# Two transformer blocks on one core: later modulation sums, spread remainders, another order of first loads

**Trace summary.** One profiled execution on the slowest core, in us unless ns is written; L12 is line 12 of the kernel. 1 busy time (PEld: TensorE's weight loads), 2 busy tenths in 40 slices (PEclk: granted clock), 3 DMA queues, 4 the chain that ended last, 5 costly groups with the idle time before them and its releaser, 6 DMA issues.

```text
span 2159.9 us, 24207 instructions
## 1 busy us (share of the span) xinstructions
PE 2026.9 (94%) x9913; PEld 1663.5 (77%) x9913; DVE 1037.0 (48%) x1388; ACT 698.2 (32%) x939; POOL 361.6 (17%) x283
## 2 busy tenths in 40 slices
PE   4999889999999999999999998998977899999988
PEld 3888768888877777688888887976766788888877
DVE  5657764554557454573232245446565422232243
ACT  2222322122233544342212232445532322222242
POOL 2302341001033210252100032001101201000120
PEclk8999989999999999999999996999978899999999
DMA  8554255565432221123233231421201132332230
GB/s 326 195 195 156 98 176 185 190 214 191 150 103 85 79 98 59 40 83 113 74 104 104 80 92 32 136 83 39 75 14 59 47 123 85 96 109 90 86 98 39
DMA packets 186096, 237.60 MB, mean 110 GB/s; under 512 B 8680, under 2 KB 167154, under 8 KB 185730
## 3 DMA queue, kind: packets, MB, share of 16 engines
q1 hardware_dynamic: 184240, 234.94, 32.9%
q10 hardware_dynamic: 1746, 1.11, 0.2%
HBM read 231.80 MB, written 4.24 MB: 109 GB/s over the span
## 4 chain that ended last, share of the span: by engine, by line
PE 49%; DVE 4%; issue 1%; ACT 1%; POOL 0%; DVEq 0%; POOLq 0%; ACTq 0%
PE bank L691 12%; PE bank L688 12%; PE bank L685 12%; PE bank L722 2%; PE bank L1180 1%; PE bank L1083 1%; PE bank L1112 1%; PE bank L1176 1%; PE bank L1116 1%; PE bank L1115 1%; PE bank L1103 0%; PE bank L729 0%; DVE w_lo L1767 0%; PE bank L1088 0%; DVE scratch L2374 0%
## 5 line engine op out<-in xcount | busy, mean ns | idle before, releaser
L1767 DVE TENSOR_TENSOR w_lo<-w_raw,w_hi 128x2048 fp32r<-128x2048 f32 (+2 forms) x170 | 367.7, 2163 | 514.6 <-ACT w_hi L1283 503.2
L685 PE MATMUL bank<-operand_hi,w_hi 128*128 128x512 f32 x1464 | 577.6, 395 | 14.1 <-issue 4.5
L691 PE MATMUL bank<-operand_lo,w_hi 128*128 128x512 f32 x1464 | 574.6, 393 | 1.0 <-DVE operand_lo L1837 0.6
L688 PE MATMUL bank<-operand_hi,w_lo 128*128 128x512 f32 x1464 | 574.7, 393 | 0.5 <-DVE w_lo L1767 0.5
L1283 ACT ACTIVATE w_hi<-w_raw 128x2048 fp32r<-128x2048 f32 (+2 forms) x170 | 297.4, 1749 | 290.8 <-PE bank L691 171.8
L685 PEld LDWEIGHTS bank<-operand_hi,w_hi 128*128 128x128 f32 x1464 | 278.1, 190 | 74.3 <-issue 11.0
L691 PEld LDWEIGHTS bank<-operand_lo,w_hi 128*128 128x128 f32 x1464 | 277.5, 190 | 61.3 <-POOL operand_lo L2481 1.8
L688 PEld LDWEIGHTS bank<-operand_hi,w_lo 128*128 128x128 f32 x1464 | 278.0, 190 | 58.3 <-DVE w_lo L1767 1.0
L688 PE MATMUL bank<-hidden_hi,w_lo 128*128 128x512 f32 x664 | 261.6, 394 | 12.2 <-DVE w_lo L1767 12.1
L685 PE MATMUL bank<-hidden_hi,w_hi 128*128 128x512 f32 x664 | 262.3, 395 | 0.5 <-ACT w_hi L1283 0.5
L691 PE MATMUL bank<-hidden_lo,w_hi 128*128 128x512 f32 x640 | 251.1, 392 | 0.0
(11 more groups left out here) (363 smaller groups left out, 2371.3 us busy)
## 6 DMA issues: line engine op xcount, KB each, us to landing
mod_raw<-in_w_ada_dram SPq DMA_DIRECT2D x42, 1024.0 KB, 5.8
w_raw<-in_ffn_w_gate_dram SPq DMA_DIRECT2D x22, 1024.0 KB, 5.4
w_raw<-in_ffn_w_up_dram SPq DMA_DIRECT2D x22, 1024.0 KB, 5.3
w_raw<-in_conv_w_in_dram SPq DMA_DIRECT2D x12, 1024.0 KB, 5.2
w_raw<-in_ffn_w_down_dram SPq DMA_DIRECT2D x16, 768.0 KB, 4.5
w_raw<-in_w_in_dram SPq DMA_DIRECT2D x12, 1024.0 KB, 5.4
w_raw<-in_w_gate_dram SPq DMA_DIRECT2D x11, 1024.0 KB, 5.3
w_raw<-in_w_up_dram SPq DMA_DIRECT2D x11, 1024.0 KB, 5.3
```

The source lines that it names most:

```text
L685: e.matmul(bank, wh[:, k, c], hi[k], start=first, stop=False)
L688: e.matmul(bank, wl[:, k, c], hi[k], start=False, stop=False)
L691: ins = e.matmul(bank, wh[:, k, c], lo[k], start=False, stop=stop and last)
L1767: e.tensor_tensor(w_lo[i % 2][:, 0:n], w_raw[i % 3][:, 0:n], w_hi[i % 2][:, 0:n].bitcast(F32), ALU.subtract).then_inc(*mark(lo_cut, "lo", i))
```

**Timings so far.**

| | us |
|---|---|
| median of 3 runs | 2161.09 (2159.89 to 2164.5) |
| the profiled execution, its own time | 2161.66 |
| its span in the profile | 2159.9 |
| TensorE matmul busy | 2026.9 (94%) |
| VectorE busy | 1037.0 (48%) |
| ScalarE busy | 698.2 (32%) |
| GpSimd busy | 361.6 (17%) |
| TensorE idle, waiting for `mod_acc` in `mod_sum`, 3 times | 20.6 |
| TensorE idle, waiting for `w_lo` in `product`, 7 times | 12.7 |
| TensorE idle ahead of its first instruction (small loads) | 18.9 |

**Task.**

```
def layer_norm(x, g, b):
    y = (xf - mu) * lax.rsqrt(var + LN_EPS) * g + b
def modulate(x, shift, scale):
    return x * (1.0 + scale[:, None, :]) + shift[:, None, :]
...
c_act = jax.nn.silu(c)
for l in range(DEPTH):                                  # DEPTH = 2
    sh1, sc1, g1, sh2, sc2, g2 = jnp.split(c_act @ w_ada[l] + b_ada[l], N_MOD, axis=-1)
    h = modulate(x, sh1, sc1)
    # l == 0: short_conv_mixer; l == 1: shared_kv (two more vectors) and forgetting_attention
    ...
    x = layer_norm(DEEPNORM_ALPHA * x + g1[:, None, :] * y, ln1_g[l], ln1_b[l])
    h = modulate(x, sh2, sc2)
    y = swiglu(h, w_gate, w_up, w_down)
    x = layer_norm(DEEPNORM_ALPHA * x + g2[:, None, :] * y, ln2_g[l], ln2_b[l])
```

**Modification.** The sum of a modulation vector stays where it was for numbers 2 to 4, and is issued two chunks later from number 5 on, on TensorE and VectorE alike. The remainders, which VectorE made in groups at tiles 3, 5 and 7 of the projection (four, two, two), are made in twos or threes behind `take` of each chunk from the middle of the projection on, and the last two after it. The first loads come in another order: six modulation steps, the first half of x, two steps, the first weight chunk, the second half of x, and only after x has landed the next two weight chunks. Loads no longer wait for the small ones. The first modulation sum stands ahead of the transposes of x and the second between its halves, the transposes use banks 2 to 5, ScalarE moves the second half of x between the first high parts, and products of `conv_c` don't wait for all of x.

```diff
+        summed_at = {4 * n + 4 + (2 if n >= 5 else 0): n for n in range(2, len(SEGS))}
...
-            for g in range(3):
+            def load_x(half):
+                c = slice(half * D // 2, (half + 1) * D // 2)
+                e.dma_start(xn[:, :, c], t["x"].rearrange("a (i p) d -> p (a i) d", p=P)[:, :, c]).then_inc(*mark(x_landed[half], "x", half))
+
+            for g in range(FIRST_STEPS - 2):
                 load_mod(g)
-            e.dma_start(xn, t["x"].rearrange("a (i p) d -> p (a i) d", p=P)).then_inc(*mark(x_landed, "x"))
-            for s in due(seen, ("small",)):
-                e.wait_ge(*s)
-            for g in range(3, FIRST_STEPS):
+            load_x(0)
+            for g in range(FIRST_STEPS - 2, FIRST_STEPS):
                 load_mod(g)
-            for i in range(3):
+            load_w(0)
+            load_x(1)
+            for s in due(seen, ("x", 1)):
+                e.wait_ge(*s)
+            for i in range(1, 3):
                 load_w(i)
...
             def take(i):
-                g = FIRST_STEPS + i
-                if g % 4 == 0 and 2 <= g // 4 - 1 < len(SEGS):
-                    mod_sum(g // 4 - 1)
+                if FIRST_STEPS + i in summed_at:
+                    mod_sum(summed_at[FIRST_STEPS + i])
...
+            mod_sum(0)
             for d in range(DT):
-                for s in due(seen, ("x",), ("x_moved", d - 4) if d >= 4 else None):
+                if d == DT // 2:
+                    mod_sum(1)
+                for s in due(seen, ("x", d // (DT // 2)), ("x_moved", d - 4) if d >= 4 else None):
                     e.wait_ge(*s)
                 for i in range(TT):
-                    ins = e.transpose(B[d % 4][:, i * P:(i + 1) * P], xn[:, i, d * P:(d + 1) * P], ident)
+                    ins = e.transpose(B[2 + d % 4][:, i * P:(i + 1) * P], xn[:, i, d * P:(d + 1) * P], ident)
                 ins.then_inc(*mark(turned_full, "x_turned", d))
-            mod_sum(0)
-            mod_sum(1)
...
-                if g % 4 == 0 and (g == 4 or 12 <= g <= STEPS):
-                    mod_add(g // 4 - 1)
+                if g in summed_at:
+                    mod_add(summed_at[g])
...
-                for i in range(0 if d == 3 else d - 1, d + 1) if d >= 3 and d % 2 and n < 3 else ():
+
+            def raw_lows(n, first, last):
+
+                for i in range(first, last):
                     for s in due(seen, ("raw", n, i), ("used", LAST_USE[n])):
...
                     take(i)
                     if c == 0 and n_ln is not None and n_ln < 3:
                         ln_columns(n_ln)
+                    if n_ln is not None and n_ln < 3 and c >= 2 * parts:
+                        done = (c - 2 * parts) * (2 if parts == 2 else 3)
+                        raw_lows(n_ln, min(done, SUMMED), min(done + (2 if parts == 2 else 3), SUMMED))
...
                 if n_ln is not None and n_ln < 3:
+                    raw_lows(n_ln, SUMMED, DT)
                     cut(where[name][-1] + 2)
...
-            for g in range(4):
+            for g in range(FIRST_STEPS - 1):
                 mod_step(g)
...
-            for g in range(4, FIRST_STEPS):
-                mod_step(g)
+            mod_add(0)
+            mod_step(FIRST_STEPS - 1)
             mod_add(1)
```

More of the change, by code:

```diff
@@ L137, in program @@
         signal = lambda name, by=1: marks.counter(ctx.enter_context(nc.semaphore(name)), by)
-        small_landed, c_landed, x_landed = (signal(n, 16) for n in ("small_landed", "c_landed", "x_landed"))
+        small_landed, c_landed = signal("small_landed", 16), signal("c_landed", 16)
+        x_landed = [signal(f"x_landed{i}", 16) for i in range(2)]
         pos_landed, p_landed, wf_landed = (signal(n, 16) for n in ("pos_landed", "p_landed", "wf_landed"))
@@ L600, in sync_program @@
             e.dma_start(c_act[:, :], t["c"].rearrange("a (p k) -> (a p) k", k=DT)).then_inc(*mark(c_landed, "c"))
-            for g in range(3):
+            def load_x(half):
+                c = slice(half * D // 2, (half + 1) * D // 2)
+                e.dma_start(xn[:, :, c], t["x"].rearrange("a (i p) d -> p (a i) d", p=P)[:, :, c]).then_inc(*mark(x_landed[half], "x", half))
+            for g in range(FIRST_STEPS - 2):
                 load_mod(g)
-            e.dma_start(xn, t["x"].rearrange("a (i p) d -> p (a i) d", p=P)).then_inc(*mark(x_landed, "x"))
-            for s in due(seen, ("small",)):
+            load_x(0)
+            for g in range(FIRST_STEPS - 2, FIRST_STEPS):
+                load_mod(g)
+            load_w(0)
+            load_x(1)
+            for s in due(seen, ("x", 1)):
                 e.wait_ge(*s)
-            for g in range(3, FIRST_STEPS):
-                load_mod(g)
-            for i in range(3):
+            for i in range(1, 3):
                 load_w(i)
@@ L659, in mod_sum @@
             def mod_sum(seg):
-                for s in due(seen, ("mod_used", 4 * seg + 3), ("mods", seg - 1) if seg else ("vecs",), ("small",)):
+                for s in due(seen, ("mod_used", 4 * seg + 3), ("mods", seg - 1) if seg else None, ("small",)):
                     e.wait_ge(*s)
@@ L838, in tensor_program @@
                     take(i)
-                    product(i, H_hi, H_lo, h0, l0_, before=[("x_moved", DT - 1)])
+                    product(i, H_hi, H_lo, h0, l0_, before=[("x_moved", DT - 1)] if name != "conv_c" else ())
             residual("conv_out", 1, G_hi, G_lo, lambda f: ("ghi", "conv", f), lambda f: ("glo", "conv", f), 0)
@@ L1377, in scalar_program, with x_move @@
                 e.dma_start(dst, src).then_inc(*mark(small_landed, "small"))
-            for d in range(DT):
+            def x_move(d):
                 for s in due(seen, ("x_turned", d)):
                     e.wait_ge(*s)
-                e.activation(X[d], B[d % 4][:, :], ACT.Copy).then_inc(*mark(act_moved, "x_moved", d))
+                e.activation(X[d], B[2 + d % 4][:, :], ACT.Copy).then_inc(*mark(act_moved, "x_moved", d))
+            sh, sh_event = mod_of("w_ada", 0, 0)
+            for d in range(DT // 2):
+                x_move(d)
             cut(0)
-            sh, sh_event = mod_of("w_ada", 0, 0)
             for d in range(DT):
+                if d < DT // 2:
+                    x_move(DT // 2 + d)
                 operand_hi(("h", "conv"), d, mod_c, sh, ("mod_c",), sh_event, ("x_moved", d))
```

**Predicted.** TensorE was taken to bound the kernel (2026.9 of 2159.9 us busy). Start 3.5 us, sums 10.5 us and remainders 11 us made 25 us, less 5 us given back later: 2141 us, range 2132 to 2151.

**Outcome.** The edit saved 1.1% of the run time.

The kernel after takes 2137.76 us (median of 4 runs, 2134.81 to 2142.22) against 2160.49 us (4 runs, 2158.56 to 2164.5) for the kernel before: 22.7 us less, a ratio of 0.9892 with a 95% interval of 0.9871 to 0.9913. The span of its profiled execution is 2133.9 us against 2159.9 us.

What follows compares the result with a forecast made beforehand.

Steps and rivals of the forecast that it cites:

- three kinds of wait: TensorE before about 960 us: waits for the first product's start, modulation sums' accumulators, and low parts held up by remainders.
- Start: Before the first product: modulation ready some 5 us sooner, second half of x still ahead; 3.5 us won.
- Sums: Accumulator waits at 233.9 and 302.7 us: first goes whole, about 4.8 us of second, slow clock; 10.5 us together.
- 2 us of slow clock: Slow stretch at the first accumulator wait, 3.82 us at 233.9 us: worth about 2 us.
- Remainders: Four in a row delay a low part: 5.1 us wait, about 2 us slow clock, 4 us elsewhere; 11 us together.
- The 4 us forecast at the other two norms: Same remainder pattern at the other two norms: waits of about 2 us each, so 4 us won.
- The 5 us taken off: Later steps: three remainders ahead of the last stream additions, 0.75 to 1.7 us each, delay the norm's sums; 5 us lost.
- The strongest way to end slower: VectorE's norm chain sets the pace, no wait shrinks; three 1.7 us remainders at two norms cost 10 us: about 2171 us.

**Why the prediction was right, and which terms were mis-sized.**

**The main cause of the 22.7 us.** Two of the fourteen modulation sums (numbers 5 and 6) stood ahead of chunks 16 and 20, at a place where TensorE reached them before VectorE had finished their accumulators: it stood still for 3.82 us and 8.54 us. Issued two chunks later, both find their accumulator ready. With sums 5 to 13 moved alone the kernel took 2145.93 us against 2162.37 us, 16.4 us less. With only sums 5 and 6 moved it was 16.1 us ahead at the fourth norm, against 16.7 us with all nine moved, and took 11.0 us less in whole runs. With the new start alone it took 4.6 us less, with the remainders spread alone 4.5 us less. These three parts add up to 25.5 us, against 22.7 us for all together; the difference lies within their intervals, as that of the moved sums alone reaches from 10 to 20 us.

**What was forecast.** A gain of 20 us, 2141 us, and the way of it: only TensorE's idle time counts, and three kinds of wait go. That held, and the three kinds of wait did go. The sizes were off in each of the three terms, and the errors went both ways, so a total only 3.2 us from the measured one is partly luck.

**Start: forecast 3.5 us, measured 4.6 us alone.** I expected the gain from the data, with the second half of x still ahead of the first product. The first product did start only 2.5 us earlier (39.61 us for 42.14 us). Yet an instruction of the first norm, on the third tile of the stream, started 5.96 us earlier than in the kernel before (201.88 us for 207.84 us). The term left out is what follows the start: the last transposes now end just where the product begins, there are no pauses between its first matmuls (1.2 us in the kernel before), and they reach full speed at 41.45 us instead of 50.50 us. Compared by the means of five traces with the old start and two with the new one, 2.4 us come from the earlier product and 2.9 us from the pauses and the clock. A run with matmuls on constants in front of the old start, which kept TensorE busy for 15.16 us, had the sum behind them at full speed, and yet its first chunk at half speed for over 7 us after three pauses of 1.36, 0.83 and 0.64 us.

**Sums: forecast 10.5 us, measured 16.4 us alone.** The step that was mis-sized most. It had 3.8 us for the first wait, 4.8 us of the second because the low part of chunk 20's weights would be the next limit, and 2 us of slow clock. The next limit was named rightly: VectorE ends that low part 43.7 us behind the first norm's reciprocal in the kernel before and 43.3 us behind it in the kernel after, and there TensorE's first product with it now starts at once, at 43.4 us instead of 52.4 us. What the sum left out is the work that stood between the end of the wait and that product. Sum 6 ran there at half speed in 3.57 us; two chunks later it takes 1.84 us. Sum 5 now runs in a stretch whose length VectorE sets, where it costs next to nothing. And the first eight matmuls of chunk 20 ran at half speed, which was quoted (0.61 over ten microseconds) and then not put into the sum; the chunk takes 10.3 us from that product on instead of 11.7 us. With the sums moved alone, 7.3 us were won up to the reciprocal, where 5.8 us were forecast, and 8.4 us behind it once sum 6 is paid, where 4.8 us were forecast: 15.7 us in all.

How much of that is clock depends on what is asked. With matmuls on constants filling most of both waits, and VectorE with no less to do, 7.1 us were won by chunk 20 and 4.1 us in a whole run: half speed behind the two waits did cost that. But with the sums moved, 13.6 of the 15.7 us are idle time of TensorE, where 8.6 us were forecast, and only about 2 us are less busy time, as new slow stretches came: one directly behind sum 5 at its new place, where it follows eight small matmuls of the norm, and one behind a wait of 1.96 us at which the kernel before had kept full clock. So the 2 us of slow clock in the forecast came out right in the balance, but by luck, as it had only the first wait's, and the half speed behind the new place of sum 5 (3.0 us in the kernel after) was not foreseen. The Trainium skill, "TensorE: Matmul & The Clock Gate", section "HAM oscillation — how this bites in real kernels", describes this pattern: matmuls that wait for data start the next burst cold. The trace agrees: the granted clock was 0.64 in the 3.2 us behind the first wait and 0.50 in the 3.4 us behind the second. It does not do so each time: behind the wait of 1.81 us that is left ahead of chunk 20's low part it stayed at 1.00.

**Remainders: forecast 11 us, measured 4.5 us alone.** This was too large. At the end of the first feed-forward part the wait of 5.14 us went as forecast and the stretch gave 5.0 us, not 7. With the remainders spread alone the reason is that 2.4 us of waiting for low parts remained there. In the kernel after only 0.7 us of such waits remain, but this stretch pays for sum 13, 1.84 us, which used to stand ahead of it (VectorE adds its bias at 596.17 us). The 4 us forecast at the other two norms came to 0 and 2.2 us. Less the 5 us taken off for these same remainders the forecast was 6 us, which is nearer to the 4.5 us. At the first norm the wait of 2.0 us for a low part did go, but VectorE was the limit one chunk later, so the time came back: with the remainders alone the wait for sum 5 grew from 3.8 us to 5.2 us, and in the kernel after TensorE waits 2.76 us ahead of chunk 16.

**The 5 us taken off.** The reason given was that three remainders would stand ahead of the additions to the stream. They do: 2.07 us of them, from 213.37 us, are followed by the addition at 215.36 us. The rounding of chunk 16's weights comes behind it on ScalarE and the low part behind that, and so the 2.76 us wait arises, with 3.4 us at half speed after it. The trace shows this order; it was not isolated by a run. The wait and the slow stretch together cost 4.5 us, but the wait of 2.0 us in chunk 14 went by the same edit: the stretch up to the first norm's reciprocal takes 39.74 us in the kernel after, against 39.12 us with the sums moved alone. So the net loss that the traces show at this norm is 0.6 us, and none shows at the third norm, where 2.2 us were won. The 5 us are not borne out at their size.

**The strongest way to end slower,** VectorE's chain through the norm setting the pace so that no wait shrinks, did not come about as a whole. For the remainders at the first norm it did hold, as nothing was won there; for the sums it did not, as both waits for accumulators went.

**What stays open.** In the profiled executions the kernel after was 28.2 us ahead at the fourth norm's reciprocal (1284.26 us for 1312.48 us) and 26.0 us at the end, in a part with the same program. Over eight profiled executions this part took 846.1 to 850.2 us, with no relation to the change, and single runs of the kernel after differ by 7.4 us. The whole-run figures of single parts are uncertain by that.

**What to carry to other kernels.**

When an engine that bounds the kernel waits for a small result, look whether that result is needed now: the vector of sum 5 is first used twelve chunks behind the place where its sum stood, and moving two sums was worth 16 of the 28 us by which the kernel after was ahead at the fourth norm (11 of 23 us in whole runs). Price a wait on TensorE as its length plus the half-speed stretch behind it, read from the granted clock or from the length of the same matmul, and put both in the sum, with the work behind the wait that moves away. Look, too, at what the moved work stands next to: at its new place this sum brought a slow stretch of its own. And when a chain on another engine feeds several waits in a row, taking away the first moves the time to the next one unless the chain itself is shortened.

**What the runs showed of the hardware.**

- A pause need not be long to matter: after 15.16 us of small matmuls and a sum at full speed, pauses of 1.36, 0.83 and 0.64 us were followed by matmuls at half speed (0.63 us each) until 55 us. Yet behind a single wait of 1.81 us in the middle of dense work the granted clock stayed at 1.00, and behind one of 2.76 us it fell. Between these, the length alone did not decide: the same wait of 1.97 us for the same low part, at 219.12 us in the kernel before, left the clock at 1.00, and in the kernel with the sums moved (1.96 us, at 217.76 us) matmuls of 0.63 us followed from 218.71 us on.
- The clock can fall while TensorE has no pause: eight and then sixteen very small matmuls in a row (1.05 and 1.95 us, from 256.55 us in the kernel after) were followed by seven matmuls of the product at half speed. In the kernel before, the eight alone (1.05 us, at 269.18 us) were not.
- Equal waits do not always have equal ends. In the 40 us behind the second norm's reciprocal the same program with the same waits (2.1 us) had a granted clock of 1.00 in the kernel before and 0.96 in three others, one of them the kernel after. And in five kernels with the same start the first chunk reached full speed at 47.5 to 51.3 us, 6.2 to 8.4 us after its first matmul.
- The granted clock was wrong ahead of its first change: from 19.3 to 23.0 us it reads 1.00 in the kernel after, while sum 0 took 3.57 us there, the time that a sum takes at half speed, against 1.92 us in the kernel before.
- A 128x128 by 128x128 matmul of float32 constants took 0.226 us at full clock (14.90 us for 66).
